# Moving five low-part splits of weights from VectorE to GpSimd, and leaving ScalarE's table loads to the program builder

## The chip, the cores and the metric

One core of one Trainium2 chip runs the whole program in a single launch. The metric is the device time of an execution in microseconds (us); three executions of the kernel before took 2529.97, 2530.9 and 2531.33 us, median 2530.9 us.

## The reference

A float32 model on 256 tokens of width 1024. First come four layers, each a mixer and then a squared-ReLU MLP (1024 to 4096 to 1024): retention, conformer convolution, stick-breaking attention, retention again. Then two "hybrid" layers, whose mixer merges a gated short convolution, a multi-scale pooling and a windowed attention with 16 query heads, followed by a SiLU-gated MLP (hidden width 2816). What matters here:

```python
def conformer_conv_mixer(xn, pw1_w, pw1_b, dw_w, dw_b, ln_w, ln_b, pw2_w, pw2_b):
    h = xn @ pw1_w + pw1_b
    a, gate = jnp.split(h, 2, axis=-1)
    h = a * jax.nn.sigmoid(gate)
    h = depthwise_conv(h, dw_w) + dw_b          # 31 taps, causal
    h = silu(layer_norm(h, ln_w, ln_b))
    return h @ pw2_w + pw2_b

# stick breaking, for each head and block of 128 queries
log_1mb = where(mask, log_sigmoid(-z), 0)
log_w = log_sigmoid(z) + reverse_cumsum(log_1mb) - log_1mb
out = where(mask, exp(log_w), 0) @ v

# rms_norm ahead of every mixer and every MLP
y = x * rsqrt(mean(x * x) + 1e-6) * w
```

(`depthwise_conv` stands for the library call of the reference.)

## The kernel before

Everything is computed transposed or by rows in tiles of 128 partitions. All weights come as a stream of **units** of 128x4096 float32 (some of the hybrid layers' are half as wide), in the order of use, each in two **pieces** of 128x2048. A unit u lives in slot u % 2 of three double buffers: `raw` (SyncE's DMA), `w_hi` and `w_lo`. To keep float32 accuracy on TensorE, each piece is split in two: ScalarE copies it rounded into `w_hi` (`split_piece`, L1101), and VectorE subtracts, `w_lo = raw - w_hi` (`split_piece`, L1514, a tensor_tensor with both inputs in SBUF). TensorE then makes three products for each pair of tiles (`three`, L679 to L681). The semaphores `hi_done` and `lo_done` count pieces in the order of the stream; TensorE waits on `lo_done` before a piece, and SyncE refills a slot of `raw` when `lo_done` says that the unit two before has been split.

The order of work on each engine is written out by hand. `ahead(v)` means "split every unit up to v that is not split yet"; `next_unit()` calls `ahead(S.u + 1)` and waits until TensorE has used the unit before. `S.split` is the next unit to split.

**Conformer** (unit numbers 32 to 37: four of pw1, two of pw2). VectorE computes five of the eight channel tiles of the 31-tap convolution: `convolve_one` (tiles 0, 1, 6) and `convolve(2, 4)` by scalar_tensor_tensor instructions of 128x256, L1815 and L1795, whose two tensor inputs (`C_U` and `C_Y` or `C_M`) are both in SBUF; it waits on its own semaphore after every second one (`link`). TensorE makes the other three tiles with diagonal matrices, which GpSimd builds from the identity (`diagonals(0)`, `(1)`, `(2)`, 31 tensor_scalar of 128x128 each, L580); `diagonals(2)` waits for the first piece of `w_hi` of unit 35. `gated(i)` forms the gated input of tiles 2i and 2i+1 from unit 32+i (L1826, one input in PSUM, one in SBUF) and is called between and within the convolutions. Among all this stand VectorE's splits: unit 35 at tap 10 of `convolve_one(1)`, unit 36 in `gated(3)`, unit 37 by `ahead(CONV_FIRST + 5)` between the normalization (L1854) and the low part of the activations (`rest_chunk`, L1567).

**Attention of a hybrid layer.** Eight rounds j of two heads each: TensorE scores, VectorE `scores(j)` (L2037 to L2046: bias, row maxima), ScalarE `exps(j)` (L1449), VectorE `probabilities(j)` (L2052 to L2054), TensorE transposes (L1035), ScalarE `turned(j)` (L1455), TensorE outputs (L1044), VectorE `outputs(j)` (L1873). GpSimd fetches the bias of round j+2 once VectorE has released round j (`bias_tile`, L538). The next weights in use are those of unit 19 of the layer (gate), then units 20 and 21 (attention output). The split of unit 20 stands on ScalarE at round 6 and on VectorE between `outputs(6)` and `outputs(7)`.

**Norms.** Each goes by halves a = 0, 1 of the tokens: VectorE adds the residual (L1598), ScalarE squares and sums (L1174), VectorE inverts (L1578, L1579), ScalarE takes the root (L1177), VectorE scales (L1636), TensorE transposes (L716), VectorE multiplies by the gain (L1642), ScalarE and VectorE split the result (L1156, L1567), and the next mixer's or MLP's first unit follows.

```python
if i == 5:                                  # stick_breaking, ScalarE
    ahead(S.u + 1)
    load_table(WITH_EXP_AND_LN)
    exp_abs(0)                              # Abs, Copy, then Exp, L1337 to L1342
    softplus(0)                             # Ln, L1348
...
for j in range(0, 8, 2):
    if j + 2 < 8: exp_abs(j + 2)
    if j == 4: chunk(0, base + 7)           # hid_hi copy, L1156
    if j == 6: ahead(S.u + 1)
    weights(j)                              # Exp, L1374
    if j + 2 < 8: softplus(j + 2)
```

Of the kernel before, what the change touches and what calls it, by code (L numbers as in the profile page):

```python
# [24 lines left out]
F32 = mybir.dt.float32  # L25
F32R = mybir.dt.float32r
ALU = mybir.AluOpType
WITH_SQRT, WITH_EXP_AND_LN = 3, 6
ACT = mybir.ActivationFunctionType
AX = mybir.AxisListType  # L30

# [14 lines left out]
FFN2_CHUNKS = D_FF2 // 256  # L46
HYBRID_UNITS = 24
# [268 lines left out]
def build_program(nc, stream, columns, x_in, rows, tables, rel_bias, bias_rows, scratch, out):  # L316
# [6 lines left out]
    with ctx:  # L323
# [151 lines left out]
        B_HOT, B_REL, B_VEC = work[:, 15360:15872], work[:, 8064:8192], work[:, 15872:16384]  # L475

        TABLES_BIAS, TABLES_RET, TABLES_CONV, TABLES_SB, TABLES_HYBRID = 6, (6, 16), 7, 12, (18, 20)
        CONV_FIRST = 16 + 2 * FFN1_CHUNKS
        ZEROED_CONV, ZEROED_SB, ZEROED_EDGES, ZEROED_Q = 4, 7, (9, 13), (11, 15)

# [53 lines left out]
        def _(pool):  # L534
# [42 lines left out]
            def diagonals(n):  # L577

                for m in range(TAPS):
                    nc.gpsimd.tensor_scalar(C_DIAG[TAPS * n + m], ident[:], colv("dw_w", KT * m + C_PE_TILES[n]), None,  # L580
                                            ALU.mult).then_inc(diag_ready, 1)

            retention(0)
            region_free()
            fetch(C_B, row_of(rows["conv_pw2_b"][0, :]))
# [7 lines left out]
            pool.wait_ge(cols_in, 16)  # L593
            diagonals(0)
            diagonals(1)
            pool.wait_ge(hi_done, 2 * (CONV_FIRST + 3) + 1)
            diagonals(2)
            region_free()
            fetch(S_MASK, tables["sb_mask"])
            fetch(S_BOUND, tables["sb_bound"])  # L600
# [11 lines left out]
            for layer in range(2):  # L612
                if layer:
                    region_free()
                fetch(work[:, 10256:12304], tables["pool"])
                fetch(work[:, 14864:14896], row_of(rows["sink"][layer, :]))
                zero(H_U[:, :, 0:1])
                zero(H_U[:, :, SEQ + 1:SEQ + 2])

                def bias_tile(j):  # L620
                    for i in range(2):
                        h = 8 * (j // 4) + 4 * i + j % 4
                        fetch(H_BIAS[:, j % 2, i, :],
                              flat[h, 0:P * 511].rearrange("(t r) -> t r", r=511)[:, 127:511], bias_in[j % 2])
                bias_tile(0)
                bias_tile(1)
                region_free()
                zero(work[64:128, 4096:6144])
                zero(work[0:64, 6144:8192])
                for j in range(2, 8):  # L630
                    region_free()
                    bias_tile(j)
            region_free()
            fetch(ROW, row_of(rows["g_final"]), row_in)
            for a in range(2):
# [455 lines left out]
        def _(act):  # L1091
# [46 lines left out]
            def await_drained(p):  # L1138
                act.wait_ge(drained[p % 2], S.at(p // 2 + 1, "p", 1, 2))

            def load_table(functions):

                nc.scalar.add_instruction(mybir.InstLoadActFuncSet(  # L1143
                    act_func_set_id=functions, name=nc.get_next_instruction_name(),
                    engine=mybir.EngineType.Activation, ins=[], outs=[]))

            def link(ins):
                ins.then_inc(sca, 1)
                act.wait_ge(sca, S.due("sca"))
# [26 lines left out]
                act.wait_ge(rinv_ready, S.due("rinv_ready"))  # L1176
                run(rstd[:, a:a + 1], rinv[:, a:a + 1], ACT.Sqrt).then_inc(rstd_ready, 1)  # L1177

            def norm(first=False, row=False, roots_loaded=True):

                if not first:
                    ahead(S.u)
                if not roots_loaded:
                    load_table(WITH_SQRT)
                for a in range(2):
                    if row:
                        norm_half(a)
                    norm_half(a, first)
                    if a == 1 and not first:
                        ahead(S.u)  # L1190
                    use(False)
                    S.v += 1
                    act.wait_ge(value_ready, S.v)
                    for g in range(2):
                        if g == 1:
                            await_drained(S.p - 1)
                        round_chunk(act_hi[:, four(g), P * a:P * (a + 1)],
                                    tiles(val[:, g, 512 * a:512 * (a + 1)], P))
                    if a == 0 and first:
                        ahead(S.u)  # L1200
# [118 lines left out]
            def stick_breaking():  # L1319
# [30 lines left out]
                for i in range(6):  # L1350
                    if i == 5:
                        ahead(S.u + 1)
                        load_table(WITH_EXP_AND_LN)
                        exp_abs(0)
                        softplus(0)
                    next_unit()
                    o, done, slot = use()
                    if i < 4:
                        run(xs[:, i % 2, :], o[:], ACT.Copy).then_inc(done, 1)
                        await_drained(S.p - 1)  # L1360
                        run(gate[:, slot, :], xs[:, i % 2, :], ACT.Square, scale=SB_DH ** -0.5).then_inc(ss_ready, 1)
                    else:
                        run(S_V[:, :, 512 * (i - 4):512 * (i - 3)], o[:].rearrange("p (a d) -> p a d", a=2),
                            ACT.Copy).then_inc(done, 1)
                    if 1 <= i <= 4:
                        turned_evac(i - 1)
                    if i < 4:
                        roots(16)
# [26 lines left out]
            def hybrid(layer):  # L1395
# [65 lines left out]
                for j in range(8):  # L1461
                    if j + 1 < 8:
                        exps(j + 1)
                    turned(j, base + (0 if j == 0 else 2 * j - 1))
                    if j == 6:
                        ahead(S.u + 1)
                    if j == 5:
                        await_drained(base + 8)
                        round_chunk(hid_hi[:, four(0), :])
# [17 lines left out]
            for i, mixer in enumerate((retention, conformer, stick_breaking, retention)):  # L1487
                norm(first=i == 0)
                mixer()
                norm(roots_loaded=i in (0, 3))  # L1490
                mlp1()
            for layer in range(2):
                norm(row=layer == 0, roots_loaded=layer == 0)
                hybrid(layer)
                norm(roots_loaded=False)
                mlp2()
            load_table(WITH_SQRT)
            for a in range(2):
                norm_half(a)
                S.due("x_ready")  # L1500
# [4 lines left out]
        def _(dve):  # L1505
# [278 lines left out]
            def conformer(layer):  # L1784
# [14 lines left out]
                        else:  # L1799
                            ins.then_inc(conv_ready, 2)  # L1800

                def convolve_one(k, between={}):

                    for m in range(TAPS):
                        if m in between:
                            between[m]()
                        dst = C_Y[:, k, :] if m % 2 == 0 else C_M
                        src = C_U[:, k, m:m + SEQ]
                        w = colv("dw_w", KT * m + k)
# [10 lines left out]
                def gated(i):  # L1820

                    o, done, slot = result(i == 0)
                    S.g += 1
                    dve.wait_ge(gate_ready, S.g)
                    for t in range(2):
# [8 lines left out]
                gated(0)  # L1834
                convolve_one(0)
                gated(1)
                convolve_one(1, {10: lambda: ahead(CONV_FIRST + 3), 24: lambda: gated(2)})
                convolve(2, 4, lambda: gated(3))
                convolve_one(6)
                use(False)  # L1840
# [12 lines left out]
                for i in range(2):  # L1853
                    tt(C_Y[:, four(i), :], C_Y[:, four(i), :], C_M.unsqueeze(1).broadcast_to([P, 4, SEQ]),  # L1854
                       ALU.mult).then_inc(normed, 1)
                ahead(CONV_FIRST + 5)
                for i in range(2):
                    rest_chunk(act_hi[:, four(i), :], act_lo[:, four(i), :])
                S.u += 2
                add_bias(C_B)  # L1860

            def release_centred():
                nc.vector.memset(small[:, 121:122], 0.0).then_inc(centred, 1)
# [82 lines left out]
            def hybrid(layer):  # L1946
# [123 lines left out]
                    if j >= 2:  # L2070
                        outputs(j - 2)
                outputs(6)
                ahead(S.u + 1)
                outputs(7)
                S.p, S.f = base + 17, base_f + 16
                sigs.append(base + 15)
                S.u += 1
                rest_hid(4)
                for i in range(2):
                    next_unit()  # L2080
                    await_drained(sigs[i])
# [55 lines left out]
```

## Time and profile before

| | |
|---|---|
| median of three executions | 2530.9 us |
| the profiled execution: its time | 2530.9 us |
| its span, first to last instruction | 2529.1 us |
| TensorE busy | 2418.7 us (96%) |
| VectorE busy | 1509.2 us (60%) |
| ScalarE busy | 1127.5 us (45%) |
| GpSimd busy | 138.0 us (5%) |
| mean granted TensorE clock | 0.987 of full speed |

The span is 1.8 us shorter than the time of the execution. Busy time is the sum of an engine's instructions; a busy TensorE is not TensorE at its peak. In a timeline a row is: start us, duration us, engine, line, operation, output<-inputs, shapes, count, and in square brackets how long the engine had been idle and what released it. A row with xN merges N instructions that follow each other.

### The profile page before, as it was taken

The numbers are of one execution on the slowest core, as the hardware profiler recorded it, in microseconds if no ns is written. First come the engines' busy times: TensorE is split into PE (matmuls) and PEld (weight loads), VectorE is DVE, ScalarE is ACT, GpSimd is POOL, SyncE is SP. The second block draws the span as 40 slices with busy tenths as digits, with TensorE's granted clock in tenths as the row PEclk, the third lists the DMA queues.
The fourth block names the chain that finished last, engine by engine and source line by source line (L and its number), as shares of the span: only waits on it lengthen the run. The fifth ranks groups of instructions, "written<-read, shape, count | busy, mean of one in ns | idle before, by whom it ended". The sixth has DMA issues, their size and how long they took to land.

```text
span 2529.1 us, 35286 instructions
## 1 busy us (share of the span) xinstructions
PE 2418.7 (96%) x14772; PEld 2159.8 (85%) x14772; DVE 1509.2 (60%) x1487; ACT 1127.5 (45%) x1111; POOL 138.0 (5%) x189
## 2 busy tenths in 40 slices
PE   7999999879999899999999999998999999989998
PEld 6787998769987789877789989998899899978997
DVE  6666556965556764586665565466645554486454
ACT  5444444134446554364444443354534443464443
POOL 0000170301000000000000000000000000010000
PEclk9999999989999999999999999999999999999999
DMA  6444654115435155535354445342444444423443
GB/s 254 175 183 175 232 201 166 67 67 208 182 150 200 40 190 199 199 135 205 151 216 184 173 164 200 150 186 86 163 197 169 184 189 162 179 99 147 187 168 130
DMA packets 68434, 424.38 MB, mean 168 GB/s; under 512 B 10848, under 2 KB 11136, under 8 KB 22496
## 3 DMA queue, kind: packets, MB, share of 16 engines
q1 hardware_dynamic: 58752, 399.83, 40.9%
q0 software_dynamic: 9568, 22.90, 2.8%
q8 instruction: 87, 1.43, 0.2%
q14 instruction: 27, 0.22, 0.0%
HBM read 421.60 MB, written 5.28 MB: 169 GB/s over the span
## 4 chain that ended last, share of the span: by engine, by line
PE 87%; DVE 9%; ACT 2%; issue 2%; DMA 0%; POOL 0%; DVEq 0%; ACTq 0%; POOLq 0%
PE pair L679 18%; PE pair L681 18%; PE pair L680 18%; PE acc L679 9%; PE acc L680 9%; PE acc L681 9%; DVE work L1815 2%; DVE work L1795 1%; PE pair L716 1%; DVE w_lo L1514 1%; PE pair L1044 1%; DVE work L2037 1%; PE pair L986 1%; DVE small L2043 1%; PE pair L842 0%
## 5 line engine op out<-in xcount | busy, mean ns | idle before, releaser
L1514 DVE TENSOR_TENSOR w_lo<-raw,w_hi 128x2048 fp32r<-128x2048 f32 (+1 forms) x404 | 859.5, 2162 | 265.1 <-ACT w_hi L1101 263.9
L1101 ACT ACTIVATE w_hi<-raw 128x2048 fp32r<-128x2048 f32 (+1 forms) x404 | 712.6, 1805 | 155.4 <-PE acc L681 135.1
L679 PE MATMUL pair<-act_hi,w_hi 128*128 128x256 f32 x2496 | 709.1, 284 | 5.8 <-DVE work L1826 3.4
L680 PE MATMUL pair<-act_lo,w_hi 128*128 128x256 f32 x2496 | 707.0, 283 | 0.0
L681 PE MATMUL pair<-act_hi,w_lo 128*128 128x256 f32 x2496 | 707.0, 283 | 0.0
L679 PEld LDWEIGHTS pair<-act_hi,w_hi 128*128 128x128 f32 x2496 | 479.6, 192 | 9.0 <-DVE work L1826 3.8
L680 PEld LDWEIGHTS pair<-act_lo,w_hi 128*128 128x128 f32 x2496 | 479.6, 192 | 2.3
L681 PEld LDWEIGHTS pair<-act_hi,w_lo 128*128 128x128 f32 x2496 | 479.6, 192 | 0.0
L679 PE MATMUL acc<-w_hi,hid_hi 128*128 128x512 f32 x848 | 334.4, 394 | 4.9 <-DVE hid_lo L1567 4.9
L680 PE MATMUL acc<-w_lo,hid_hi 128*128 128x512 f32 x848 | 331.2, 391 | 0.0
L681 PE MATMUL acc<-w_hi,hid_lo 128*128 128x512 f32 x848 | 330.7, 390 | 0.0
L679 PE MATMUL pair<-w_hi,act_hi 128*128 128x512 f32 (+1 forms) x576 | 226.0, 392 | 10.4 <-DVE w_lo L1514 6.3
L681 PE MATMUL pair<-w_hi,act_lo 128*128 128x512 f32 (+1 forms) x576 | 222.1, 386 | 0.0
L680 PE MATMUL pair<-w_lo,act_hi 128*128 128x512 f32 (+1 forms) x576 | 222.0, 385 | 0.0
L679 PEld LDWEIGHTS acc<-w_hi,hid_hi 128*128 128x128 f32 x848 | 159.8, 188 | 38.1 <-DVE hid_lo L1567 5.4
L681 PEld LDWEIGHTS acc<-w_hi,hid_lo 128*128 128x128 f32 x848 | 159.6, 188 | 33.9
L680 PEld LDWEIGHTS acc<-w_lo,hid_hi 128*128 128x128 f32 x848 | 159.7, 188 | 32.4 <-issue 1.4
L1657 DVE TENSOR_TENSOR val<-gate 128x1024 f32<-128x1024 f32 x32 | 39.2, 1226 | 210.2 <-ACT gate L1205 210.2
L1205 ACT ACTIVATE gate<-pair 128x1024 f32<-128x1024 f32 x32 | 32.9, 1027 | 247.5 <-PE pair L681 239.5
L679 PEld LDWEIGHTS pair<-w_hi,act_hi 128*128 128x128 f32 x576 | 109.0, 189 | 36.0 <-issue 9.9
L681 PEld LDWEIGHTS pair<-w_hi,act_lo 128*128 128x128 f32 x576 | 108.9, 189 | 22.0
L680 PEld LDWEIGHTS pair<-w_lo,act_hi 128*128 128x128 f32 x576 | 109.1, 189 | 21.2 <-issue 0.7
(208 smaller groups left out, 2573.3 us busy)
## 6 DMA issues: line engine op xcount, KB each, us to landing
raw<-weights SPq DMA_DIRECT2D x356, 1024.0 KB, 6.7
raw<-weights SPq DMA_DIRECT2D x48, 512.0 KB, 6.3
work<-bias_scratch POOLq DMA_DIRECT2D x32, 192.0 KB, 4.0
bias_scratch<-bias_rows POOLq DMA_DIRECT2D x4, 1024.0 KB, 22.7
work<-ret_gn_w POOLq DMA_DIRECT2D x8, 256.0 KB, 5.3
work<-ret_gn_b POOLq DMA_DIRECT2D x8, 256.0 KB, 5.8
work<-table_pool POOLq DMA_DIRECT2D x2, 1024.0 KB, 5.6
work<-table_decay POOLq DMA_DIRECT2D x2, 768.0 KB, 7.1
```

What stands on the lines that cost most here:

```text
L679: mm(o, a_hi, b_hi, start=start, stop=False)
L680: mm(o, a_hi, b_lo, start=False, stop=False)
L681: return mm(o, a_lo, b_hi, start=False, stop=stop)
L716: last = tr(o[:, P * k:P * (k + 1)], xs[:, a, P * k:P * (k + 1)], ident[:])
L986: last = mm(o[:, (k % 4) * SEQ:(k % 4 + 1) * SEQ], H_UP[:, s, k * P:(k + 1) * P], H_POOL[:, k // 2, s, :], start=s == 0, stop=s == 1)
L1044: last = mm(o[:, 512 * i:512 * i + SEQ], H_V[:, s, P * (j // 4):P * (j // 4) + P], H_PT[:, j % 2, i, s, :], start=s == 0, stop=s == 1)
L1101: run(w_hi[slot][:, part], raw[slot][:, part], ACT.Copy).then_inc(hi_done, 1)
L1205: run(gate[:, slot, :], o[:], ACT.Relu).then_inc(done, 1)
L1514: tt(w_lo[slot][:, part], raw[slot][:, part], w_hi[slot][:, part].bitcast(F32), ALU.subtract).then_inc(lo_done, 1)
L1657: tt(val[:, S.c % 2, :], gate[:, slot, :], gate[:, slot, :], ALU.mult).then_inc(value_ready, 1)
L1795: ins = stt(C_Y[:, k, :], C_U[:, k, m:m + SEQ], colv("dw_w", KT * m + k), C_Y[:, k, :], ALU.mult, ALU.add)
L1815: ins = stt(dst, src, w, dst, ALU.mult, ALU.add)
```

## The change

The splits `w_lo = raw - w_hi` of units 35, 36 and 37 and, in each hybrid layer, of unit 20 of the layer go from VectorE to GpSimd as `split_low`, 10 tensor_tensor instructions of 128x2048 in all. On GpSimd the one of unit 35 stands between `diagonals(1)` and `diagonals(2)`, those of 36 and 37 after `diagonals(2)`, and that of unit 20 after the last `bias_tile` of the layer. VectorE waits for `lo_done` at the end of the conformer and after `rest_hid(4)` of the attention. ScalarE's part of unit 20 moves from round 6 to round 1, `gated(2)` from tap 24 to tap 16. The seven hand-written table loads go.

```diff
-WITH_SQRT, WITH_EXP_AND_LN = 3, 6
+        ATTN_OUT = [n_units - 2 * FFN2_CHUNKS * (2 - layer) - HYBRID_UNITS * (1 - layer) - 4 for layer in range(2)]
+            def split_low(u):
+                slot = u % 2
+                for piece in range(2):
+                    part = place_of(u, piece)
+                    pool.wait_ge(lo_done, 2 * u + piece)
+                    pool.wait_ge(hi_done, 2 * u + 1 + piece)
+                    nc.gpsimd.tensor_tensor(w_lo[slot][:, part], raw[slot][:, part], w_hi[slot][:, part].bitcast(F32),
+                                            ALU.subtract).then_inc(lo_done, 1)
             diagonals(0)
             diagonals(1)
-            pool.wait_ge(hi_done, 2 * (CONV_FIRST + 3) + 1)
+            split_low(CONV_FIRST + 3)
             diagonals(2)
+            split_low(CONV_FIRST + 4)
+            split_low(CONV_FIRST + 5)
...
                 for j in range(2, 8):
                     region_free()
                     bias_tile(j)
+                split_low(ATTN_OUT[layer])
...
-            def load_table(functions):
-                nc.scalar.add_instruction(mybir.InstLoadActFuncSet(
-                    act_func_set_id=functions, name=nc.get_next_instruction_name(),
-                    engine=mybir.EngineType.Activation, ins=[], outs=[]))
...
-            def norm(first=False, row=False, roots_loaded=True):
+            def norm(first=False, row=False):
                 if not first:
                     ahead(S.u)
-                if not roots_loaded:
-                    load_table(WITH_SQRT)
...
                     if i == 5:
                         ahead(S.u + 1)
-                        load_table(WITH_EXP_AND_LN)
                         exp_abs(0)
...
                     turned(j, base + (0 if j == 0 else 2 * j - 1))
-                    if j == 6:
+                    if j == 1:
                         ahead(S.u + 1)
...
-            load_table(WITH_SQRT)
             for a in range(2):
                 norm_half(a)
...
                 def gated(i):
                     o, done, slot = result(i == 0)
+                    if i == 0:
+                        S.split += 3
...
                 gated(0)
                 convolve_one(0)
                 gated(1)
-                convolve_one(1, {10: lambda: ahead(CONV_FIRST + 3), 24: lambda: gated(2)})
+                convolve_one(1, lambda: gated(2))       # called at tap 16
                 convolve(2, 4, lambda: gated(3))
...
-                ahead(CONV_FIRST + 5)
                 for i in range(2):
                     rest_chunk(act_hi[:, four(i), :], act_lo[:, four(i), :])
                 S.u += 2
                 add_bias(C_B)
+                dve.wait_ge(lo_done, 2 * S.split)
...
                 outputs(6)
-                ahead(S.u + 1)
                 outputs(7)
                 S.p, S.f = base + 17, base_f + 16
                 sigs.append(base + 15)
                 S.u += 1
+                S.split += 1
                 rest_hid(4)
+                dve.wait_ge(lo_done, 2 * S.split)
```

## Rows read from the trace of the kernel before

**Rows 1.** The page, chain of work that ended last, shares by engine

```profile
PE 87%; DVE 9%; ACT 2%; issue 2%; DMA 0%; POOL 0%; DVEq 0%; ACTq 0%; POOLq 0%
```

**Rows 2.** Timeline of VectorE in the conformer mixer

```profile
432.03 14.02 DVE L1815 SCALAR_TENSOR_TENSOR work<-work,cols 128x256 f32<-128x256 f32 x29
...
452.31 4.49 DVE L1514 TENSOR_TENSOR w_lo<-raw,w_hi 128x2048 fp32r<-128x2048 f32 x2
...
491.82 4.49 DVE L1514 TENSOR_TENSOR w_lo<-raw,w_hi 128x2048 fp32r<-128x2048 f32 x2
...
502.30 13.32 DVE L1815 SCALAR_TENSOR_TENSOR work<-work,cols 128x256 f32<-128x256 f32 x29
...
517.30 1.22 DVE L1844 TENSOR_TENSOR work<-work,pair 128x1024 f32<-128x1024 f32 x1 [1.22 <-PE pair L890]
...
529.96 4.49 DVE L1514 TENSOR_TENSOR w_lo<-raw,w_hi 128x2048 fp32r<-128x2048 f32 x2
534.36 2.36 DVE L1567 TENSOR_TENSOR act_lo<-val,act_hi 128x1024 fp32r<-128x1024 f32 x2
```

**Rows 3.** Timeline of ScalarE in the same mixer

```profile
435.95 3.72 ACT L1101 ACTIVATE w_hi<-raw 128x2048 fp32r<-128x2048 f32 x2
...
527.23 0.42 ACT L1309 ACTIVATE work<-work 128x256 f32<-128x256 f32 x1 [5.07 <-DVE work L1851]
527.67 1.28 ACT L1313 ACT_TABLE_LOAD   x1
528.96 2.08 ACT L1313 ACTIVATE val<-work,cols 128x256 f32<-128x256 f32 x4
531.07 1.06 ACT L1156 ACTIVATE act_hi<-val 128x1024 fp32r<-128x1024 f32 x1
```

**Rows 4.** Timeline of GpSimd: two diagonals, and two memsets

```profile
313.01 0.60 POOL L580 TENSOR_SCALAR work<-ident,cols 128x128 f32<-128x128 f32 x1
...
452.64 4.55 POOL L580 TENSOR_SCALAR val<-ident,cols 128x128 f32<-128x128 f32 x1
...
1548.44 3.67 POOL L545 MEMSET work<- 64x2048 f32 x2 [252.39 <-DVE small L1585]
```

**Rows 5.** Timeline of VectorE: two with GpSimd active, the last without

```profile
446.56 0.86 DVE L1826 SCALAR_TENSOR_TENSOR work<-pair,cols,gate 128x256 f32<-128x256 f32 x2
...
460.07 0.59 DVE L1815 SCALAR_TENSOR_TENSOR work<-work,cols 128x256 f32<-128x256 f32 x1
...
510.04 0.48 DVE L1815 SCALAR_TENSOR_TENSOR work<-work,cols 128x256 f32<-128x256 f32 x1
```

**Rows 6.** Timelines of GpSimd and VectorE in the first hybrid layer's attention

```profile
1719.81 1.06 POOL L538 DMA_DIRECT2D work<-bias_scratch  x2 [4.43 <-DVE small L1585]
...
1721.57 1.23 DVE L2054 TENSOR_TENSOR work<-work,small 128x1024 f32<-128x1024 f32 x1
...
1744.03 4.49 DVE L1514 TENSOR_TENSOR w_lo<-raw,w_hi 128x2048 fp32r<-128x2048 f32 x2
1750.62 0.86 DVE L1873 COPY val<-pair 64x256 f32<-64x256 f32 x2 [2.10 <-PE pair L1044]
```

**Rows 7.** Groups by line, ScalarE: the hand-written table loads

```profile
L1143 ACT ACT_TABLE_LOAD x7 | 9.0, 1283 | 0.1
```

**Rows 8.** Timelines of ScalarE and TensorE in the norm behind the conformer

```profile
556.47 0.19 ACT L1174 ACTIVATION_READ_ACCUMULATOR work<-x 128x1 f32 x1
557.08 0.20 ACT L1177 ACTIVATE small<-small 128x1 f32<-128x1 f32 x1 [0.42 <-DVE small L1579]
...
561.50 0.47 PE L679 MATMUL acc<-w_hi,act_hi 128*128 128x512 f32 x1 [0.83 <-issue]
```

**Rows 9.** Timeline of ScalarE in the stick-breaking mixer, j = 4

```profile
847.62 1.58 ACT L1342 ACTIVATE work<-work 128x768 f32<-128x768 f32 x2
849.23 1.06 ACT L1156 ACTIVATE hid_hi<-val 128x1024 fp32r<-128x1024 f32 x1
850.30 0.84 ACT L1374 ACTIVATE work<-work 128x768 f32<-128x768 f32 x1
```

More of the change, by code:

```diff
@@ L1489, in _ @@
                 mixer()
-                norm(roots_loaded=i in (0, 3))
+                norm()
                 mlp1()
             for layer in range(2):
-                norm(row=layer == 0, roots_loaded=layer == 0)
+                norm(row=layer == 0)
                 hybrid(layer)
-                norm(roots_loaded=False)
+                norm()
                 mlp2()
-            load_table(WITH_SQRT)
             for a in range(2):
@@ L1800, in convolve, with convolve_one @@
                             ins.then_inc(conv_ready, 2)
-                def convolve_one(k, between={}):
+                def convolve_one(k, middle=None):
                     for m in range(TAPS):
-                        if m in between:
-                            between[m]()
+                        if m == 16 and middle is not None:
+                            middle()
                         dst = C_Y[:, k, :] if m % 2 == 0 else C_M
```

## The prediction, made before the changed kernel ran

> **What bounds the kernel now.** I read the page first, then the chain of waits, then timelines where the change acts. TensorE carries 87% of the chain that ended last, VectorE 9% [rows 1]. So in most of the program VectorE's and ScalarE's times count for nothing; what matters is whether the edited places lie in VectorE's 9%. Two do. In the conformer VectorE goes from one 128x256 instruction to the next without a pause from 432.03 to about 515.7 us, with two splits of 4.49 us among them, and only then, at 517.30, takes the mean from TensorE [rows 2]: the stretch is bound by VectorE. The same holds in the attention rounds, where TensorE waits for each VectorE result. The end of that stretch is different: the split of unit 20, 4.49 us at 1744.03, is followed by a VectorE that is idle 2.10 us before the copy at 1750.62, waiting for TensorE [rows 6].
>
> **What the change takes off VectorE.** Units 35 and 36 stand in the bound stretch: 2 x 4.49 = 9.0 us [rows 2]. Unit 37 stands at 529.96 to 534.45, ahead of the low part of the activations at 534.36; ScalarE had that chunk rounded at 531.07 + 1.06 = 532.13 [rows 2, 3]. Without the split the low part starts then, so 534.36 - 532.13 = 2.2 us are gained and not 4.5. Unit 20, twice: nothing, it is hidden behind TensorE now; in a shorter attention it would be worth at most the 4.49 less the 2.10 of idle. Together -11.2 us.
>
> **What it adds on GpSimd.** Ten tensor_tensor instructions of 128x2048 with both inputs in SBUF. The trace has no such instruction on GpSimd. From below: a memset of 2048 elements per partition takes 3.67/2 = 1.84 us and reads nothing. From above: a 128-element tensor_scalar takes 0.60 us, about 0.58 of it before the next can start; if all of that went by elements, 2048 would take 16 x 0.58 = 9.3 us [rows 4]. Between the two I work from the memset's rate, 1.84/2048 = 0.9 ns per element: two operands at that rate are 3.7 us, and some 0.5 us of fixed cost (0.60 less 128 x 0.9 ns) make 4.2 us. I take this end since a 128-element instruction is nearly all fixed cost, while the memset has the size in question. As for the finish of this work: unit 35 is split by about 447 and 37 by about 490, long before TensorE wants 36 and 37 behind the normalization; so nobody waits for GpSimd's results themselves.
>
> **What it costs VectorE all the same.** One GpSimd tensor_scalar, normally 0.60 us, took 4.55 us while VectorE ran the two splits of 452.31 to 456.80: it began at 452.64 and ended at 457.19, after both [rows 2, 4]. So the two engines exclude each other when both read SBUF in this way; GpSimd waited for the whole of two VectorE instructions. The other direction is seen too: with GpSimd active, VectorE's two-input instruction takes 0.59 us against 0.48 without, 0.11 us more, which is 128 elements at 0.9 ns; and an instruction with one of its inputs in PSUM keeps 0.86/2 = 0.43 us [rows 5]. The cadence says the same: 14.02 us for 29 against 13.32 us [rows 2]. I therefore forecast that a GpSimd split holds back every VectorE instruction with two SBUF inputs for the time in which its elements stream, 3.7 us, instead of the 0.11 us of a diagonal. GpSimd gets in, since VectorE pauses after every second tap for its own semaphore. The Trainium skill (SBUF — State Buffer, "SBUF: two separate sides") says that this pair of ports is an exclusive lock, held for the full instruction, against a VectorE instruction with two SBUF inputs; the 4.55 us agrees. The skill (GPSIMD Engine Reference, "Elementwise — side-by-side cycle accounting") measures 4497 ns for this instruction; by an estimate from that page, with the hold 0.5 us shorter, the sum below would be 3 us higher.
>
> Conformer: the first piece of unit 35 can go once its rounded half is there, 435.95 plus about 1.9 us [rows 3]. All six pieces then fall before VectorE's end of the convolutions. 6 x 3.7 = 22.2 us, against 9.0 + 2.2 saved: **+11.0 us**. Moving `gated(2)` eight taps earlier only lets TensorE do unit 35 sooner; TensorE is not what ends this stretch, 0.
>
> Attention: the split starts after the last bias fetch, 1719.81 + 1.06 = 1720.87, with VectorE in round 5; the next large instruction, due at 1721.57, has two SBUF inputs and is on the path [rows 6]. Two pieces hold it 2 x 3.7 = 7.4 us, less some 0.3 us in which VectorE has one-input work. Behind the held instruction queue VectorE's own next rounds, and TensorE's transposes and ScalarE's exponentials wait for those. Nothing is saved, so +7.1 us a layer: **+14.2 us**. ScalarE's rounding of unit 20 in round 1, 3.7 us, puts the exponentials of round 3 later but still ahead of VectorE's turn: 0; its price without that cover would be 3.7 us a layer.
>
> **Table loads.** A load takes 1.283 us [rows 7]. By hand it stood in ScalarE's wait ahead of the norm. The builder's load will stand between the sum (ends 556.66) and the root (557.08), where ScalarE is idle only 0.42 us [rows 8]. The root is then 556.66 + 1.28 + 0.02 - 557.08 = 0.88 us late, and the root leads through scaling, transposes and low part to the TensorE instruction at 561.50, which had 0.83 us of idle before it and starts when that chain ends [rows 8]. Six norms: **+5.3 us**; if the chain had slack, 0. In rows the load costs its 1.28 us and no more: the root ends at 527.65, the load runs from 527.67 to 528.95, the next activation starts at 528.96 [rows 3]. The Trainium skill (ScalarE: Activation LUTs, "What ACT_TABLE_LOAD costs") has a drain of about 1380 ns on top; then each norm would lose 2.3 us and the sum would be 8 us higher. The rows show no drain, so I leave it out.
>
> Stick-breaking: table 6 has both Exp and Ln. Without the hand the builder may take one table for Exp and another for Ln; no row shows which. Then Exp and Ln alternate, 9 loads instead of 1, at most 8 x 1.28 = 10.3 us, at least 0. I take the alternation, but most of these loads lie in ScalarE's waits. Where there is none is j = 4: exponentials, copy and weights follow without a gap at 847.62, 849.23 and 850.30 [rows 9], so a load there goes in whole, 1.3 us, and the other rounds together give 0.1: **+1.4 us**.
>
> **Sum.** +11.0 + 14.2 + 5.3 + 1.4 = +31.9 us. The profiled execution took 2530.9 us (span 2529.1), the same as the median: 2530.9 + 31.9 = 2562.8 us.
>
> **Rivals.**
> 1. GpSimd does not hold VectorE back over its whole streaming time: the two share by turns and VectorE loses little. Place: the conformer. Then -11.2 + 5.3 + 1.4 = -4.5 us, 2526.4, or 2519.7 if the table loads also hide. It decides at a hold h with 10 h - 0.6 - 11.2 + 6.7 = 0, so 0.5 us a piece. For it: the extra on VectorE is only seen as 0.11 us so far. Against: GpSimd's 4.55 us.
> 2. Sharing at half speed: each piece costs VectorE half its time, 1.85 us. 18.5 - 0.3 - 11.2 + 6.7 = +13.7 us, 2544.6.
> 3. GpSimd's instruction is far slower, 9.3 us, hold 8.8 us: 88 - 0.6 - 11.2 + 6.7 = +82.9 us, 2613.8.
> 4. The pieces do not find VectorE bound in the attention (its rounds catch up behind TensorE): +31.9 - 14.2 = +17.7 us, 2548.6.
>
> **Chances.** Forecast 0.63; rival 1 0.12; rival 2 0.08; rival 3 0.05; rival 4 0.12. Range 2540 to 2580 us: below it reaches over rivals 2 and 4, above it takes a hold of 5.4 us. It leaves out rivals 1 and 3. A change under 0.2% (5 us) can't be told from none. Rivals 2 to 4 and the forecast are slower, 0.88; rival 1 divides into within 0.2% (loads as forecast), 0.07, and faster (loads hidden), 0.05.
>
> **What would show it.** Ten GpSimd tensor_tensor near 4.2 us. VectorE instructions L1815, L1795 and L2054 of about 4 us beside them, and 86 us of convolutions grown to about 99. The round with L2054 near 1733 longer by 7 us in both hybrid layers. Six roots L1177 with a load ahead and 1.3 us of distance from the sum. Nine loads at L1342, L1348 and L1374 (one each: one table serves both). The forecast is wrong if VectorE's two-input instructions keep their 0.48 us beside a GpSimd split, or if GpSimd's split is far from 4.2 us; each 0.1 us of hold moves the sum by 1 us.

## The result and the profile after

The changed kernel takes 2570.2 us (median of four executions, 2569.77 to 2570.93) against 2530.56 us before: ratio 1.0156, 95% interval 1.0139 to 1.0174. That is 39.6 us slower; 31.9 were forecast, and the time lies within the forecast range of 2540 to 2580 us. The profiled execution took 2570.75 us with a span of 2569.0, 39.9 more than before. Of the executions of experiment 3, one of 3179.31 us at a granted clock of 0.71, against 0.98 in its others, is left out of every comparison.

The page of the changed kernel, chain of work that ended last; it answers to [rows 1]:

```profile
PE 86%; DVE 10%; ACT 3%; issue 1%; DMA 0%; POOL 0%; DVEq 0%; ACTq 0%
```

The groups by line of the changed kernel, GpSimd: the ten splits (L591) have a mean of 4634 ns.

```profile
L591 POOL TENSOR_TENSOR w_lo<-raw,w_hi 128x2048 fp32r<-128x2048 f32 x10 | 46.3, 4634 | 81.3 <-ACT w_hi L1115 80.9
```

Timeline of VectorE in the conformer, changed kernel; it answers to [rows 2] (L1815 and L1795 are now L1819 and L1799, L1844 is L1850, L1567 is L1571). The row at 437.99 is a single tap out of the 29 of the row above it:

```profile
431.58 22.43 DVE L1819 SCALAR_TENSOR_TENSOR work<-work,cols 128x256 f32<-128x256 f32 x29
...
437.99 4.73 DVE L1819 SCALAR_TENSOR_TENSOR work<-work,cols 128x256 f32<-128x256 f32 x1
...
472.62 39.89 DVE L1799 SCALAR_TENSOR_TENSOR work<-work,cols 128x256 f32<-128x256 f32 x50
...
518.63 13.32 DVE L1819 SCALAR_TENSOR_TENSOR work<-work,cols 128x256 f32<-128x256 f32 x29
...
533.62 1.22 DVE L1850 TENSOR_TENSOR work<-work,pair 128x1024 f32<-128x1024 f32 x1 [1.22 <-PE pair L904]
...
548.66 1.23 DVE L1571 TENSOR_TENSOR act_lo<-val,act_hi 128x1024 fp32r<-128x1024 f32 x1 [2.11 <-ACT act_hi L1164]
```

And GpSimd beside it:

```profile
437.56 9.62 POOL L591 TENSOR_TENSOR w_lo<-raw,w_hi 128x2048 fp32r<-128x2048 f32 x2 [73.14 <-ACT w_hi L1115]
447.16 14.07 POOL L580 TENSOR_SCALAR work<-ident,cols 128x128 f32<-128x128 f32 x21
...
473.19 9.55 POOL L591 TENSOR_TENSOR w_lo<-raw,w_hi 128x2048 fp32r<-128x2048 f32 x2 [5.42 <-ACT w_hi L1115]
485.05 9.37 POOL L591 TENSOR_TENSOR w_lo<-raw,w_hi 128x2048 fp32r<-128x2048 f32 x2 [2.31 <-ACT w_hi L1115]
```

The 29 taps of tile 0, 14.02 us before, take 22.43 with one unit's split beside them, and the same number of the last tile, with GpSimd idle, still takes 13.32. So the loss lies where GpSimd's splits lie. It is made of six taps, one beside each of the six pieces, that last 4.6 to 4.8 us in place of 0.5. From the first tap to the mean it is 85.27 us before (517.30 - 432.03) and 102.04 after; from there to the first low part 17.06 before and 15.04 after.

The attention of the first hybrid layer, round 5, in the changed kernel, VectorE and GpSimd (columns as before); it answers to [rows 6]:

```profile
1738.65 4.75 DVE L2050 TENSOR_TENSOR small<-small,work 128x4 f32<-128x4 f32 x1
1743.44 0.17 DVE L2051 TENSOR_SCALAR small<-small 128x4 f32<-128x4 f32 x1
1743.64 4.34 DVE L2052 TENSOR_TENSOR small<-work,small 128x4 f32<-128x4 f32 x1
1747.90 0.15 DVE L2058 TENSOR_TENSOR small<-small 128x4 f32<-128x4 f32 x1
...
1738.86 9.10 POOL L591 TENSOR_TENSOR w_lo<-raw,w_hi 128x2048 fp32r<-128x2048 f32 x2
```

Two instructions on 4 elements, 0.16 us each in any other round, last 4.75 and 4.34 us. The round takes 14.25 us instead of 5.49.

The norm behind the conformer, ScalarE, changed kernel; it answers to [rows 8]:

```profile
570.87 0.19 ACT L1182 ACTIVATION_READ_ACCUMULATOR work<-x 128x1 f32 x1
571.07 1.28 ACT L1185 ACT_TABLE_LOAD   x1
572.37 0.20 ACT L1185 ACTIVATE small<-small 128x1 f32<-128x1 f32 x1
```

The root starts 1.50 us after the sum instead of 0.61. The table loads of the changed kernel, groups by line, those that are new:

```profile
L1185 ACT ACT_TABLE_LOAD x6 | 7.7, 1283 | 0.1
...
L1348 ACT ACT_TABLE_LOAD x4 | 5.1, 1283 | 0.1
L1354 ACT ACT_TABLE_LOAD x4 | 5.1, 1283 | 0.1
```

With one at L1379 these are 9 in the stick-breaking mixer: Exp and Ln alternate between two tables. ScalarE's timeline there, j = 0 and j = 4, answers to [rows 9]:

```profile
840.73 1.28 ACT L1348 ACT_TABLE_LOAD   x1
842.03 1.58 ACT L1348 ACTIVATE work<-work 128x768 f32<-128x768 f32 x2
843.64 0.84 ACT L1379 ACTIVATE work<-work 128x768 f32<-128x768 f32 x1
...
863.01 1.28 ACT L1348 ACT_TABLE_LOAD   x1
864.30 1.58 ACT L1348 ACTIVATE work<-work 128x768 f32<-128x768 f32 x2
865.91 1.06 ACT L1164 ACTIVATE hid_hi<-val 128x1024 fp32r<-128x1024 f32 x1
866.87 1.56 ACT L1379 ACTIVATE work<-work 128x768 f32<-128x768 f32 x2
```

Where the 39.9 us are, from the distances between the starts of the residual additions in both traces:

| stage | forecast, us | measured, us |
|---|---|---|
| conformer mixer | +11.0 | +14.8 |
| stick-breaking mixer | +1.4 | +2.5 |
| six norms with a load (0.87 to 0.9 each) | +5.3 | +5.3 |
| hybrid mixers, loads of the norms taken off | +14.2 | +7.5 and +10.2 |
| all others together | 0 | -0.4 |

Five of the six norms lie in stages of their own, 0.87 to 0.89 us longer. The sixth lies in the stage of the second hybrid mixer, which is 11.1 us longer; its root is 0.90 us later, as the other five are, and 0.9 us are taken off. How far one profile can be trusted is seen in stages that an experiment leaves as they were: against the kernel before, the stick-breaking mixer and the norms with their MLPs keep their length within 0.2 us, the conformer mixer is -0.2 to +2.2 us off, a hybrid mixer -2.4 to +0.4 us, and in experiment 1 +2.8 beyond its load.

### The profile page after: what moved, and what is told of

Same layout as the page of the kernel before. It is cut to its first block, busy times and chain, and to the rows that moved or that the text cites. A ratio compares the mean times of both kernels' runs of the same rounds, so it can differ in the third digit from the quotient of the medians.

```text
span 2569.0 us, 35304 instructions
## 1 busy us (share of the span) xinstructions
PE 2421.5 (94%) x14772; PEld 2162.4 (84%) x14772; DVE 1530.4 (60%) x1477; ACT 1137.2 (44%) x1119; POOL 180.5 (7%) x199
## 4 chain that ended last, share of the span: by engine, by line
PE 86%; DVE 10%; ACT 3%; issue 1%; DMA 0%; POOL 0%; DVEq 0%; ACTq 0%
PE pair L693 18%; PE pair L695 17%; PE pair L694 17%; PE acc L693 9%; PE acc L694 9%; PE acc L695 9%; DVE work L1819 2%; DVE work L1799 2%; PE pair L730 1%; PE pair L1058 1%; PE acc L1037 1%; ACT work L1182 1%; PE pair L1000 1%; DVE work L2043 1%; ACT act_hi L1164 0%
## 5 line engine op out<-in xcount | busy, mean ns | idle before, releaser
L1518 DVE TENSOR_TENSOR w_lo<-raw,w_hi 128x2048 fp32r<-128x2048 f32 (+1 forms) x394 | 836.8, 2158 | 262.9 <-ACT w_hi L1115 261.9
L694 PEld LDWEIGHTS pair<-w_lo,act_hi 128*128 128x128 f32 x576 | 108.8, 189 | 21.1 <-issue 0.7
```

The costliest lines, as they stand in the source:

```text
L694: mm(o, a_hi, b_lo, start=False, stop=False)
L1518: tt(w_lo[slot][:, part], raw[slot][:, part], w_hi[slot][:, part].bitcast(F32), ALU.subtract).then_inc(lo_done, 1)
```

## The experiments

Each is told with the part of its edit that matters; `split_low`, the count `S.split` and VectorE's wait for `lo_done` are as in the changed kernel wherever GpSimd does a split. Runs of the first four share one set of runs of the kernel before (median 2530.11 us), the next four another (2529.58 us), the last has its own (2530.73 us). The attention rounds are distances between the starts of `scores(j)` on VectorE; an undisturbed one is 5.49 us.

**1. The table loads alone.**

```diff
                 if not first:
                     ahead(S.u)
-                if not roots_loaded:
-                    load_table(WITH_SQRT)
...
                         ahead(S.u + 1)
-                        load_table(WITH_EXP_AND_LN)
...
-            load_table(WITH_SQRT)
             for a in range(2):
```

> Only the seven hand-written table loads are taken out; all splits stay on VectorE. The changed kernel's stages add up to +0.87 us for each of six norms and +2.5 us for the stick-breaking mixer, so if these parts simply add, this kernel is 5.3 + 2.5 = 7.8 us slower than before (+0.31%), with 47 loads instead of 39. Rival: part of the 7.6 us that I give to the loads comes from elsewhere (the shift of the stages against each other); then it is under 5 us. If a drain stood behind each load, the norms alone would give 13 us.

Measured: 2540.23 us, ratio 1.0036 (1.0022 to 1.0050), so 6 to 13 us slower. In its profile the norms give 0.9 us each and the stick-breaking mixer 2.4. Another 2.8 us stand in the last hybrid mixer, where no load was changed but that of the norm ahead: 1.4 around its first units and 1.5 at the end of the attention. The latter goes with TensorE's clock. Stretches of 18 us from the last round of that attention on, first this kernel, then the kernel before (columns: us, then busy us and count of PE, PEld, DVE, ACT, POOL, then the granted clock, DMA share, GB/s):

```profile
2262.00:2280.00 18.00, 14.80 (x79) 12.84 (x79) 12.69 (x23) 10.24 (x18) 0.00 (x0) 0.81 0.00 1
```

```profile
2254.00:2272.00 18.00, 14.50 (x85) 12.58 (x86) 14.18 (x24) 10.84 (x21) 0.00 (x0) 0.91 0.00 1
```

The clock is 0.81 against 0.91, and TensorE does its groups of matmuls in the same order: the eight output matmuls that start 6.7 us into the round in both take 3.75 us against 2.73. The theory of the loads holds in its parts; how much of the remaining 2.8 us belongs to the loads is open.

**2. The conformer alone.**

```diff
-            pool.wait_ge(hi_done, 2 * (CONV_FIRST + 3) + 1)
+            split_low(CONV_FIRST + 3)
             diagonals(2)
+            split_low(CONV_FIRST + 4)
+            split_low(CONV_FIRST + 5)
...
-                convolve_one(1, {10: lambda: ahead(CONV_FIRST + 3), 24: lambda: gated(2)})
+                convolve_one(1, {16: lambda: gated(2)})
...
-                ahead(CONV_FIRST + 5)
```

> Only the conformer part: units 35, 36 and 37 split on GpSimd, gated(2) at tap 16, hand-written loads kept. Theory (a two-input VectorE instruction waits for the whole GpSimd split, hold about 4.3 us a piece): 6 x 4.3 - 9.0 = +16.8 us on the convolutions, -2.0 us behind them, so +14.8 us (+0.58%). Rival (the convolutions are longer for another reason, such as the moved gated(2) or a TensorE that is late): the bound end would wait for TensorE and not for VectorE's own instructions, and the sum would differ from 14.8.

Measured: 2544.16 us, ratio 1.0057 (1.0040 to 1.0073), 14.1 us slower; the conformer's stage in the profile is 14.7 us longer, 102.0 us from the first tap to the mean. As the theory says.

**3. The attention alone.**

```diff
                     bias_tile(j)
+                split_low(ATTN_OUT[layer])
...
-                    if j == 6:
+                    if j == 1:
                         ahead(S.u + 1)
...
                 outputs(6)
-                ahead(S.u + 1)
                 outputs(7)
```

> Only the attention part, in both hybrid layers: unit 20 of the layer split on GpSimd behind the last bias fetch, ScalarE's part in round 1. Theory (exclusion): one round 8.8 us longer in each layer, of which a slower TensorE clock behind the pause may add about 1 us or the end may give back as much: +16 to +20 us in all (+0.63 to 0.79%). Rival (ScalarE's moved rounding does part of it): round 2 or 3 would be longer too.

Measured: 2551.2 us (median of three), ratio 1.0084 (1.0064 to 1.0104), 21.1 us slower and so just above the 16 to 20 expected. Round 5 is 14.25 us long in both layers. Rounds 2 and 3 are not longer in either layer (4.61 and 5.48 us; before 4.61 and 6.41 in the first, 4.61 and 5.48 in the second), so ScalarE's moved rounding costs nothing; experiment 5 has it too and keeps the total. The stages of the two mixers are 5.9 and 12.7 us longer. Round 6 is 6.03 us in the first layer and 6.79 in the second instead of 5.48. So the hold is the same 8.76 us in both and what is added or given back behind it is not. The three parts together make 0.36 + 0.57 + 0.84 = 1.77%, the whole change 1.56%, within their intervals.

**4. The same splits in pauses of VectorE.** No GpSimd; unit 36 behind `release_centred()`, unit 37 around the first low part.

```diff
                 def gated(i):
-                    o, done, slot = result(i == 0)
+                    o, done, slot = result(i == 0) if i < 3 else unsplit_result()
...
                 release_centred()
+                ahead(CONV_FIRST + 4)
                 o, done = fetch_pair()
...
-                ahead(CONV_FIRST + 5)
-                for i in range(2):
-                    rest_chunk(act_hi[:, four(i), :], act_lo[:, four(i), :])
+                split_piece(S.split, 0)
+                rest_chunk(act_hi[:, four(0), :], act_lo[:, four(0), :])
+                split_piece(S.split, 1)
+                S.split += 1
+                rest_chunk(act_hi[:, four(1), :], act_lo[:, four(1), :])
```

> The kernel before with the same splits kept on VectorE but moved into pauses that its profile shows: unit 36 from within the convolutions to the 5.2 us in which VectorE waits for the variance, and the second piece of unit 37 behind the first low part of the activations. If the convolutions are bound by VectorE alone, 4.5 us come off there, and 2.2 us ahead of the first low part: -6.7 us (-0.26%), 2524 us. Rival: TensorE's third convolution tile or its weights are next in line and take some of it back; then -2 to -5 us.

Measured: 2524.71 us, ratio 0.9977 (0.9968 to 0.9987): 5.4 us faster than the kernel before. Timeline of VectorE:

```profile
512.66 1.22 DVE L1849 TENSOR_TENSOR work<-work,pair 128x1024 f32<-128x1024 f32 x1 [1.22 <-PE pair L890]
...
515.05 2.29 DVE L1514 TENSOR_TENSOR w_lo<-raw,w_hi 128x2048 fp32r<-128x2048 f32 x1
...
521.37 0.42 DVE L1855 TENSOR_SCALAR work<-pair 128x256 f32<-128x256 f32 x1 [1.83 <-PE pair L896]
...
528.54 1.22 DVE L1567 TENSOR_TENSOR act_lo<-val,act_hi 128x1024 fp32r<-128x1024 f32 x1
```

From the first tap to the mean it is 80.9 us instead of 85.3, so 4.4 us less, and unit 36 fits into the pause. Of the further 2.2 us only 1.2 are kept (512.66 to 528.54 is 15.9 us, before 17.1): the variance arrives at 521.37, 8.7 us after the mean instead of 7.7. That is no proof that TensorE took a part back, as the rival has it: in the runs that leave the conformer as it was, this distance is 7.6 to 9.1 us. The interval of the total, 3.3 to 8.1 us, holds the 6.7 of the theory and part of the rival's 2 to 5, so the total does not decide either.

**5. GpSimd's attention split, later.** As experiment 3, with one more `release()` behind `outputs(6)` that GpSimd awaits.

```diff
                     bias_tile(j)
+                region_free()
+                split_low(ATTN_OUT[layer])
...
                 outputs(6)
+                release()
                 outputs(7)
```

> As the attention part alone, but GpSimd starts the split only when VectorE has finished outputs(6), where VectorE waits for TensorE and has one-input copies only. Theory (the loss is a matter of which VectorE instructions run beside the split): GpSimd's 2 x 4.6 us run from about 1744 to 1753.5 us and hold at most the low part of hid by 0.7 us; the total is within 2 us of before. Rival (a split on GpSimd costs its length wherever it stands, since TensorE needs the unit's low part): +9 us a layer or +18 in all.

Measured: 2529.53 us, ratio 1.0001 (0.9991 to 1.0010). GpSimd, then VectorE:

```profile
1743.60 9.28 POOL L590 TENSOR_TENSOR w_lo<-raw,w_hi 128x2048 fp32r<-128x2048 f32 x2 [23.57 <-DVE small L1597]
```

```profile
1752.00 1.96 DVE L1579 TENSOR_TENSOR hid_lo<-val,hid_hi 128x1024 fp32r<-128x1024 f32 x1 [1.13 <-ACT hid_hi L1168]
```

The same 9.3 us of GpSimd cost nothing; the one two-input instruction that meets their end takes 1.96 us instead of 1.22. So the price lies in the company and not in GpSimd's length. What is left of it was expected: 0.7 us, hidden.

**6. Quarters.** As experiment 3, each piece in four instructions of 512 elements, `lo_done` on the fourth.

```diff
-                    nc.gpsimd.tensor_tensor(w_lo[slot][:, part], raw[slot][:, part], w_hi[slot][:, part].bitcast(F32),
-                                            ALU.subtract).then_inc(lo_done, 1)
+                    for q in range(4):
+                        at = slice(part.start + 512 * q, part.start + 512 * (q + 1))
+                        ins = nc.gpsimd.tensor_tensor(w_lo[slot][:, at], raw[slot][:, at],
+                                                      w_hi[slot][:, at].bitcast(F32), ALU.subtract)
+                    ins.then_inc(lo_done, 1)
```

> As the attention part alone, each piece on GpSimd in four instructions of 512 elements instead of one of 2048. Theory (exclusion lasts one instruction): a held VectorE instruction waits at most about 1.2 us instead of 4.75, and VectorE's one-input work and TensorE-bound pauses run beside the rest, so a layer loses about 4 us (3 to 6) instead of 8.8. Rival (the hold is the sum of the elements read, whatever the cut): 8 us or more a layer as before.

Measured: 2543.94 us, ratio 1.0056 (1.0039 to 1.0073). Rounds 5 and 6 take 12.17 and 5.73 us, so 6.9 us more than two undisturbed ones. VectorE, then GpSimd:

```profile
1721.09 5.16 DVE L2058 TENSOR_TENSOR small<-small,work 128x4 f32<-128x4 f32 x1
...
1726.49 1.10 DVE L2060 TENSOR_TENSOR small<-work,small 128x4 f32<-128x4 f32 x1
...
1727.91 1.97 DVE L2068 TENSOR_TENSOR work<-work,small 128x1024 f32<-128x1024 f32 x1
```

```profile
1721.30 10.94 POOL L592 TENSOR_TENSOR w_lo<-raw,w_hi 128x512 fp32r<-128x512 f32 x8
```

Neither side: my "one instruction, at most 1.2 us" is refuted, since 5.16 us is four quarters, and the rival's 8 us is not reached. But only the first piece holds VectorE through all its quarters. The quarters of the second piece follow each other just as closely, and there L2060 is held by the first alone (1726.30 to 1727.57) and L2068 by the second alone (1727.54 to 1728.80); then the third, from 1728.76, waits for VectorE and lasts 2.25 us. The second layer shows the same four durations within 0.01 us. Why the first piece differs is open. It led to experiment 9.

**7. A memset in place of the subtraction.** As experiment 3; the low part of unit 20's weights is left out.

```diff
+                    nc.gpsimd.memset(w_lo[slot][:, part].bitcast(F32), 0.0).then_inc(lo_done, 1)
```

> As the attention part alone, but GpSimd fills the pieces with zeros by a memset (reads nothing), so the low part of unit 20's weights is left out. If the exclusion is about what GpSimd reads: VectorE's small two-input instructions keep 0.16 us and the total is within 2 us of before. If any GpSimd instruction that uses SBUF excludes VectorE's two-input ones: each piece holds for its length, about 1.8 us, +3.7 us a layer.

Measured, a single execution: 2534.52 us, 4.9 more than before, which is neither the 2 nor the 7.4 us of the two hypotheses; round 5 is 7.15 us in both layers, 1.7 more. GpSimd, then VectorE:

```profile
1720.37 3.69 POOL L590 MEMSET w_lo<- 128x2048 f32 x2
```

```profile
1720.39 1.83 DVE L2055 TENSOR_SCALAR small<-small 128x4 f32<-128x4 f32 x1
1722.26 0.16 DVE L2056 TENSOR_TENSOR small<-work,small 128x4 f32<-128x4 f32 x1
```

The two-input instruction keeps its 0.16 us beside the second memset (1722.25 to 1724.06), as the first theory has it. But the one-input TENSOR_SCALAR, 0.17 us elsewhere, is held for 1.83 us by the first. Both hypotheses had looked at two-input instructions only. The rounds explain 3.3 of the 4.9 us; the rest lies within what untouched stages differ by. The Trainium skill (SBUF — State Buffer, "SBUF: two separate sides") has both: a VectorE instruction in a 2-port performance mode is excluded by any GpSimd instruction, one with two SBUF inputs only by a GpSimd instruction that reads SBUF; these rows agree, if the TENSOR_SCALAR runs in that mode, which no row shows.

**8. One input.** As experiment 3; GpSimd writes 0 x raw, so the low part of unit 20's weights is left out.

```diff
+                    nc.gpsimd.tensor_scalar(w_lo[slot][:, part], raw[slot][:, part], 0.0, None,
+                                            ALU.mult).then_inc(lo_done, 1)
```

> As the attention part alone, but GpSimd makes 0 x raw by a tensor_scalar of 128x2048 (one input), so the low part of unit 20's weights is left out. By the rate of my prediction, 0.9 ns per element and operand, it lasts about 0.5 + 1.8 = 2.3 us and holds 1.8 to 2.2 us a piece, about +4 us a layer, half of the two-input split. Rival (only a GpSimd instruction with two inputs excludes): no hold. Rival (the hold is independent of the operands): 4.4 us a piece.

Measured, a single execution: 2549.53 us; round 5 is 14.21 and 14.20 us. GpSimd, then VectorE:

```profile
1720.11 10.85 POOL L590 TENSOR_SCALAR w_lo<-raw 128x2048 fp32r<-128x2048 f32 x2
```

```profile
1719.89 3.91 DVE L2055 TENSOR_TENSOR small<-small,work 128x4 f32<-128x4 f32 x1
1723.84 1.70 DVE L2056 TENSOR_SCALAR small<-small 128x4 f32<-128x4 f32 x1
...
1725.65 3.60 DVE L2063 TENSOR_TENSOR small<-small 128x4 f32<-128x4 f32 x1
...
1729.50 1.23 DVE L2065 TENSOR_TENSOR work<-work,small 128x1024 f32<-128x1024 f32 x1
```

An instruction with one input lasts 5.4 us, longer than the 4.5 of the one with two, and VectorE loses the same 8.7 us. Pricing GpSimd by the memset's rate for each operand, the working of my prediction, is wrong. The sum is the same, but not its parts. The two GpSimd instructions run from 1720.11 to 1725.51 and from 1725.59 to 1730.96. Beside each, VectorE's two-input instruction is let go 3.7 us after the start, 1.7 us before the end (at 1723.80 and 1729.25), and L2065, also with two inputs, then runs in its usual 1.23 us. Only the one-input TENSOR_SCALAR is held to the end, 1725.54. The second layer shows the same. So here the hold of a two-input instruction is shorter than the GpSimd instruction; beside the two-input split it is as long (4.75 us to 1743.41, the split's end at 1743.38).

**9. Quarters with a gap.** As experiment 6, GpSimd waits for a semaphore of its own after each quarter.

```diff
                     for q in range(4):
+                        if q:
+                            pool.wait_ge(quarter, S.due("quarter"))
...
+                        ins.then_inc(lo_done if q == 3 else quarter, 1)
```

> As the quarters, but GpSimd waits for its own semaphore after each instruction of 512 elements. In the quarters without that wait a 0.16 us VectorE instruction was held for 5.16 us, so across several GpSimd instructions in a row. Theory (the exclusion ends only where the holder has a gap in its stream, on either engine): with a gap after each quarter no VectorE instruction waits over about 1.5 us, and the round that was 5.49 us long, 12.17 with the quarters, comes to 8 to 10 us since VectorE's reduce, copy and PSUM-fed instructions run beside GpSimd. Rival (the 5.16 us were the sum of an unlucky order, the lock falls after each instruction anyway): no change, 12 us.

Measured: 2542.74 us, ratio 1.0048 (1.0031 to 1.0065). VectorE:

```profile
1721.09 1.52 DVE L2061 TENSOR_TENSOR small<-small,work 128x4 f32<-128x4 f32 x1
...
1722.85 1.10 DVE L2063 TENSOR_TENSOR small<-work,small 128x4 f32<-128x4 f32 x1
...
1724.27 2.08 DVE L2071 TENSOR_TENSOR work<-work,small 128x1024 f32<-128x1024 f32 x1
```

The longest hold falls from 5.16 us to 1.52 (2.08 is 1.22 of its own and 0.86 of waiting). Rounds 5 and 6 are 8.65 and 7.60 us: 5.3 us more than undisturbed, against 6.9 with quarters and 8.8 in round 5 alone with whole pieces. So with a gap of 0.07 to 0.08 us after each quarter no VectorE instruction is held beyond one quarter. A gap is enough; that it is needed is not shown, since in experiment 6 VectorE was twice let in between two quarters without one. The forecast of 8 to 10 us for the round is met, though the hold then goes on in the next round. The total is 12.0 us above before, against 14.4 with quarters.

## Why the prediction was right, and where it was not

- **What bounds the kernel.** The two places on VectorE's part of the chain were the right ones; experiments 2 and 3 put 14.7 and some 18.6 us there. Taking VectorE's splits out of its bound stretch is worth what [rows 2] say: experiment 4 gets 4.4 us for unit 36.
- **What comes off VectorE.** -9.0 us in the convolutions, which no run isolates (one of the two units gave 4.4 in experiment 4); behind them -2.2 forecast and -2.0 measured (17.06 to 15.04 us). Nothing for unit 20, as the unchanged total of experiment 5 shows, where it is off VectorE as well.
- **VectorE is held by GpSimd.** Right in kind and in place: experiment 5 takes the company away and the loss is gone. The forecast had named L2054 as the instruction that is held in the attention; it was two instructions on 4 elements just ahead of it, for 4.75 and 4.34 us. Rivals 1 and 2 fall with L2050, held for the full length of the GpSimd instruction; rival 4 falls with the longer hybrid stages; rival 3 with 4.5 us instead of 9.3.
- **The size of the hold, the step that was mis-sized.** The prediction had "two operands at that rate are 3.7 us" and took the hold 0.5 us shorter than the instruction's 4.2. The undisturbed split lasts 4.5 us and holds for nearly all of it: (16.8 + 9.0)/6 = 4.3 us a piece in the conformer, 8.76/2 = 4.4 in the attention. Ten pieces times 0.6 to 0.7 us are 6 to 7 of the 8 us that were missing. The ground of the price was wrong too: experiment 8.
- **Attention, what follows the hold.** 7.1 us a layer forecast, 7.5 and 10.2 measured. The first layer gives back 0.6 us, since a bias for which VectorE waited before arrived sooner (round 1 is 5.99 us instead of 6.60), and 0.6 at its end; neither is an effect of the split, as round 1 is 5.99 us in experiments 1 and 2 too. The second pays 1.2 us more in round 6 (6.72 us). There TensorE's clock fell while it stood. Changed kernel, the stretch with the hold:

```profile
2276.00:2292.00 16.00, 6.30 (x21) 5.36 (x21) 15.60 (x19) 5.37 (x19) 8.09 (x2) 0.68 0.36 144
```

  TensorE was busy 6.3 of 16 us and granted 0.68, which is between its two levels, 1.2 and 2.4 GHz. The prediction had no term for this.
- **Norms.** +0.88 us each forecast; 0.87 to 0.89 measured in the five that can be read as stages, and 0.90 at the root in all six. Nothing but the load stands between sum and root (571.07 to 572.35, root at 572.37). The Trainium skill (ScalarE: Activation LUTs, "What ACT_TABLE_LOAD costs") adds a drain of about 1380 ns to a switch; by these rows there is none beyond the 0.01 to 0.02 us on each side, and the measurement decides.
- **Stick-breaking.** The alternation and the nine loads came; +1.4 us forecast, +2.5 measured, most of it in the round that was named. From the first log weights of a round (L1919, now L1925) to those of the next it was 11.30, 11.31 and 12.82 us before and is 11.48, 11.30 and 15.18 us now: +0.2 in j = 0, where the exponentials, late by a load, run straight into the weights (842.03 to 843.64), nothing in j = 2, and +2.4 in j = 4. There the load makes TensorE wait 2.22 us for the weights instead of 1.05, so 1.2 us, as forecast. The other 1.1 us are the mis-sized part of this term: after the longer wait the granted clock was 0.76 in the 7 us from 865.4 on, against 1.00 in the like stretch before, and the output matmuls took 4.6 us instead of 3.4. Experiment 1, with the same loads, loses 2.4 us too, but 1.8 of them in j = 0 and 0.5 in j = 4.

Left open: how much of the 2.8 us in the last mixer of experiment 1 comes from the loads, why one row of quarters held VectorE through and the next did not, and which part of the second layer's 1.2 us is clock and which order of TensorE's work.

## What to carry to other kernels

Moving work from a bound engine to an idle one is worth its time only if the two don't exclude each other: look in the trace for an instruction of the idle engine that is far longer when it meets the other (here 4.55 us for 0.60), and price the move with the full length of the new instruction, not with its own engine's idle time (beside a one-input tensor_scalar of GpSimd the hold was shorter, 3.7 of 5.4 us, for VectorE's two-input instructions). If it has to go there, give it the stretches in which the other engine waits; better still, put the work into the pauses of the engine that has it: three units on GpSimd cost 14.8 us here, and two of them in VectorE's pauses gave 5.4 us. A table load placed by hand ahead of a wait is free, and the same load between two dependent steps costs its length less the wait it finds there.

## What the runs showed of the hardware that was not expected

- An exclusion between VectorE and GpSimd can run over several instructions without a gap, on either side: 4.55 us over two of VectorE's [rows 4], 5.16 us over four of GpSimd's. It need not: beside the next four of GpSimd's, just as close, it ended after one (1.10 us). With a semaphore wait in between, 0.07 to 0.08 us of gap, it never went beyond one (experiment 9).
- Beside a one-input tensor_scalar of GpSimd, 5.4 us long, VectorE's two-input instructions were held for 3.7 us only, its one-input TENSOR_SCALAR to the end (experiment 8).
- A GpSimd memset, which reads nothing, holds a one-input TENSOR_SCALAR of VectorE (1.83 us for 0.17) and not a two-input TENSOR_TENSOR (0.16).
- On GpSimd a one-input tensor_scalar of 128x2048 lasts 5.4 us (experiment 8), a two-input tensor_tensor 4.51 (changed kernel, attention), a memset 1.8 (experiment 7). The tensor_tensor of 512 elements takes about 1.27 us, so (4.51 - 1.27)/1536 = 2.1 ns per element and 0.2 us fixed.
